# Norm spreads and decay/beta columns as fp32r products of rounded parts and remainders

## The edit

The spread of the norms takes an fp32r right side `npair`: rows 0 to 31 hold the inverted roots rounded to fp32r, rows 32 to 39 their remainders, and the left side `two` has ones in rows i and 32 + i, so one product adds both parts. For this the row pattern `pick` repeats every 32 columns, and the sums of squares come out in rows i and 32 + i. The decay/beta weights are split into `wpair`, 8 rounded columns and 8 columns of remainders for each tile of channels; each is multiplied by `Xl` and `Xh`, and VectorE adds the two groups of 8 columns after the transposes. VectorE makes `wpair` in the step `("ab", 0)`, and `npair` in the step `("root", 0)`.

```diff
--- before.py
+++ after.py
@@ -63,7 +63,7 @@
 
 CON = {}
 _at = 0
-for _n, _w in (("ident", 128), ("ones", 1), ("pick", 15), ("cum_p", 128), ("blk_p", 128), ("strict_p", 128), ("cum_s", 64),
+for _n, _w in (("ident", 128), ("ones", 1), ("pick", 47), ("cum_p", 128), ("blk_p", 128), ("strict_p", 128), ("cum_s", 64),
                ("blk_s", 64), ("strict_s", 64), ("ind_p", 8), ("ind_s", 8), ("lev", 6 * 128), ("lev0t", 128),
                ("invcnt", 64), ("before", 64),
                ("upto", 128), ("slot", 128), ("tok", 3)):
@@ -99,7 +99,7 @@
 
 
         (con, par, X, Xh, Xl, raw, Wh, Wl, wsm, sq, std, rstd, ab, sc, gs, tmp3, gate, posm,
-         gslot, flag, warm, row, TOP) = lay(
+         gslot, flag, warm, row, two, TOP) = lay(
             0, ("con", [128, NCON], f32), ("par", [128, DEPTH, NPAR], f32),
             ("X", [128, KT, T], f32),
             ("Xh", [128, KT, T], f32r), ("Xl", [128, KT, T], f32r),
@@ -113,7 +113,7 @@
             ("tmp3", [128, 3, 3, 4], f32),
             ("gate", [128, 3, NE + 1], f32), ("posm", [128, 3, NE + 1], f32),
             ("gslot", [128, NE], f32), ("flag", [128, 1], mybir.dt.int32), ("warm", [1, 1], f32),
-            ("row", [128, NE], mybir.dt.int32))
+            ("row", [128, NE], mybir.dt.int32), ("two", [128, 8], f32r))
 
         SQAT = sum(size(s) for s in ([1, NCON], [1, DEPTH, NPAR], [1, KT, T], [1, KT, T], [1, KT, T], [1, 3, 2, UNIT],
                                      [1, 3, UNIT], [1, 3, UNIT], [1, KT, 8]))
@@ -140,7 +140,10 @@
             ("yb", [128, 2, T], f32))
 
         gb, dec, uu, wT, vn, tt = XX, YY, XX, T1, NN, yb
+        (wpair, _) = lay(TEMP, ("wpair", [128, 16 * (KT - 1) + WIN], f32r))
+        (npair, _) = lay(TEMP - size([1, 12, NSEQ, SB]) - size([1, 12, SB]) - size([1, H, T]), ("npair", [128, T], f32r))
         (vblk, _) = lay(E3 - size([1, 2, T]) - 4 * size([1, H, 128]), ("vblk", [128, NSEQ, 128], f32))
+        wcols = wpair[:, 0:16 * KT].rearrange("p (k a n) -> p k a n", a=2, n=8)
         (pw, _) = lay(max(E1, E2), ("pw", [128, 2, PB + SEQ], f32))
         (dh, _) = lay(max(E1, E2), ("dh", [128, 3, T], f32r))
         (dl, _) = lay(TEMP + 7 * size([1, H, 128]), ("dl", [128, 3, T], f32r))
@@ -194,6 +197,9 @@
 
         def spread(i):
             return C("ident")[:, i:i + 1].broadcast_to([128, 128])
+
+        def both(i):
+            return two[:, i:i + 1].broadcast_to([128, 128])
 
         def P(l, name, i=0):
             o, _ = PAR[name]
@@ -218,6 +224,7 @@
         qc_done, qt_done, qs_done, sqr_done = sem("qc_done"), sem("qt_done"), sem("qs_done"), sem("sqr_done")
         ssq_done, nrm_root, nrm_inv = sem("ssq_done"), sem("nrm_root"), sem("nrm_inv")
         tails_done = sem("tails_done")
+        two_made, wpair_made, npair_made = sem("two_made"), sem("wpair_made"), sem("npair_made")
         ab_done, ab_copied, ab_act, ab_dve = sem("ab_done"), sem("ab_copied"), sem("ab_act"), sem("ab_dve")
         glu_done, tap_made, tap_added, z_done, d_made = sem("glu_done"), sem("tap_made"), sem("tap_added"), sem("z_done"), sem("d_made")
         ln_sum, ln_cent, ln_sq, ln_sqs = sem("ln_sum"), sem("ln_cent"), sem("ln_sq"), sem("ln_sqs")
@@ -762,7 +769,7 @@
                 for t in range(3):
                     ins = act.activation(ab[0:rows(t), t, :], PS[7][0:rows(t), WIN * t:WIN * t + 8], ACT.Copy)
                 ins.then_inc(ab_copied, 1)
-                act.wait_ge(ab_dve, 2 * l + 1)
+                act.wait_ge(ab_dve, 3 * l + 2)
                 link(act.activation(tmp3[:, 1, :, :], tmp3[:, 0, :, :], ACT.Abs))
                 link(act.activation(tmp3[:, 1, :, :], tmp3[:, 1, :, :], ACT.Exp, scale=-1.0))
                 act.activation(tmp3[:, 1, :, :], tmp3[:, 1, :, :], ACT.Ln, bias=1.0).then_inc(ab_act, 1)
@@ -1127,8 +1134,7 @@
             def eight(at, bank, x_ready, made):
 
                 for k in range(KT):
-                    if x_ready:
-                        pe.wait_ge(aff_done, x_ready + k + 1)
+                    pe.wait_ge(aff_done, x_ready + k + 1)
                     ins = pe.matmul(bank[0:WIN, 0:T], wsm[:, at + 8 * k:at + 8 * k + WIN], X[:, k, :], start=(k == 0),
                                     stop=(k == KT - 1))
                 ins.then_inc(made, 1)
@@ -1142,8 +1148,12 @@
             def ab_part(l, stage):
 
                 if stage == 0:
-                    pe.wait_ge(state_in, 48 * (l + 1))
-                    eight(WAB, PS[6], shifts(l, 1) - KT if l else 0, ab_made)
+                    pe.wait_ge(wpair_made, l + 1)
+                    for k in range(KT):
+                        w = wpair[:, 16 * k:16 * k + WIN]
+                        pe.matmul(PS[6][0:WIN, 0:T], w, Xl[:, k, :], start=(k == 0), stop=False)
+                        ins = pe.matmul(PS[6][0:WIN, 0:T], w, Xh[:, k, :], start=False, stop=(k == KT - 1))
+                    ins.then_inc(ab_made, 1)
                 else:
                     pe.wait_ge(ab_moved, l + 1)
                     by_token(PS[7], ab_done)
@@ -1193,8 +1203,8 @@
                         if h < 2:
                             ins.then_inc(rms_sum, 1)
                 elif name[0] == "n":
-                    pe.wait_ge(nrm_inv, l + 1)
-                    ins = pe.matmul(b[:, 0:T], spread(int(name[1])), rstd[:, :], start=True, stop=True)
+                    pe.wait_ge(npair_made, l + 1)
+                    ins = pe.matmul(b[:, 0:T], both(int(name[1])), npair[:, :], start=True, stop=True)
                 elif name[0] == "b":
                     pe.wait_ge(rms_inv, l + 1)
                     ins = pe.matmul(b[:, 0:T], spread(int(name[1])), rstd[:, :], start=True, stop=True)
@@ -1623,9 +1633,13 @@
             def ab_part(l):
                 a = PAR["dt"][0]
                 dve.wait_ge(ab_copied, l + 1)
+                low = PS[7][:, 0:3 * WIN].rearrange("p (t n) -> p t n", t=3)[:, :, 8:16]
+                dve.tensor_tensor(ab[:, 0:2, :], ab[:, 0:2, :], low[:, 0:2, :], ALU.add)
+                dve.tensor_tensor(ab[0:64, 2, :], ab[0:64, 2, :], low[0:64, 2, :], ALU.add).then_inc(ab_dve, 1)
+                dve.wait_ge(ab_dve, 3 * l + 1)
                 dve.tensor_tensor(tmp3[:, 0, :, :], ab[:, :, 0:4], over(par[:, l, a:a + 4], 3), ALU.add).then_inc(ab_dve, 1)
                 dve.wait_ge(ab_act, 3 * l + 3)
-                dve.wait_ge(ab_dve, 2 * l + 1)
+                dve.wait_ge(ab_dve, 3 * l + 2)
 
                 link(dve.scalar_tensor_tensor(out=tmp3[:, 1, :, :], in0=tmp3[:, 0, :, :], scalar=0.0, in1=tmp3[:, 1, :, :],
                                               op0=ALU.max, op1=ALU.add))
@@ -1635,9 +1649,26 @@
                 link(dve.tensor_scalar(sc[:, 1, :, :], sc[:, 1, :, :], 0.5, 0.5, ALU.mult, ALU.add))
                 dve.tensor_scalar(sc[:, 2, :, :], sc[:, 1, :, :], 0.5, None, ALU.mult).then_inc(ab_dve, 1)
 
+            def weight_pairs(l):
+
+                dve.wait_ge(state_in, 48 * (l + 1))
+                if l:
+                    dve.wait_ge(ab_made, l)
+                else:
+                    dve.wait_ge(con_in, 48)
+                    dve.tensor_tensor(two[:, :], C("ident")[:, 0:8], C("ident")[:, 32:40], ALU.add).then_inc(two_made, 1)
+                dve.memset(wpair[:, 16 * KT:].bitcast(f32), 0.0)
+                link(dve.tensor_copy(wcols[:, :, 0, :], wab[:, :, :]))
+                dve.tensor_tensor(wcols[:, :, 1, :], wab[:, :, :], wcols[:, :, 0, :].bitcast(f32), ALU.subtract)\
+                    .then_inc(wpair_made, 1)
+
             def root(l):
                 dve.wait_ge(nrm_root, l + 1)
                 dve.reciprocal(rstd[:, :], std[:, :]).then_inc(nrm_inv, 1)
+                dve.wait_ge(nrm_inv, l + 1)
+                link(dve.tensor_copy(npair[:, :], rstd[:, :]))
+                dve.tensor_tensor(npair[32:40, :], rstd[32:40, :], npair[32:40, :].bitcast(f32), ALU.subtract)\
+                    .then_inc(npair_made, 1)
 
             summed = [0]
 
@@ -1772,7 +1803,7 @@
 
             def decays_along(l, t):
 
-                dve.wait_ge(ab_dve, 2 * l + 2)
+                dve.wait_ge(ab_dve, 3 * l + 3)
                 if t:
                     dve.wait_ge(*read(l, t - 1, "p1"))
                 dve.tensor_copy(gb[:, :, :], along(sc[:, 0, t, :], 128)).then_inc(gb_made, 1)
@@ -2189,6 +2220,8 @@
                         qact(l, x)
                     elif kind == "glu":
                         glu(l, x)
+                    elif (kind, x) == ("ab", 0):
+                        weight_pairs(l)
                     elif (kind, x) == ("ab", 1):
                         ab_part(l)
                         decays_along(l, 0)
@@ -2248,7 +2281,7 @@
 
     put("ident", (i == j).astype(np.float32))
     put("ones", np.ones((128, 1), np.float32))
-    put("pick", np.tile((np.arange(15) == 7).astype(np.float32), (128, 1)))
+    put("pick", np.tile((np.arange(47) % 32 == 7).astype(np.float32), (128, 1)))
     for p, n, c in (("p", 128, CHUNK), ("s", 64, TS)):
         a, b = i[:n], j[:, :n]
```

## The program it belongs to

```python
D_MODEL, SEQ, DEPTH, DEC_BATCH, DEC_SEQ = 1024, 256, 2, 8, 8     # 256 + 64 = 320 tokens
DN_HEADS, DN_DK, DN_DV, CHUNK = 4, 128, 128, 64

def l2norm(x):
    xf = x.astype(jnp.float32)
    return (xf * lax.rsqrt(jnp.sum(xf * xf, -1, keepdims=True) + L2_EPS)).astype(x.dtype)

def token_mixers(h, ...):
    p = h @ w_in
    ...
    qkv, nb_qkv = causal_depthwise(p[..., QKV_OFF:QKV_OFF + QKV_WIDTH], buf_qkv, w_short)
    qkv = jax.nn.silu(qkv)
    q = l2norm(qkv[..., :DN_QK].reshape(B, T, DN_HEADS, DN_DK)) * (DN_DK ** -0.5)
    k = l2norm(qkv[..., DN_QK:2 * DN_QK].reshape(B, T, DN_HEADS, DN_DK))
    v = qkv[..., 2 * DN_QK:].reshape(B, T, DN_HEADS, DN_DV)
    a_raw = p[..., DNA_OFF:DNA_OFF + DN_HEADS].astype(jnp.float32)
    g = -jnp.exp(a_log.astype(jnp.float32)) * jax.nn.softplus(a_raw + dt_bias.astype(jnp.float32))
    beta = jax.nn.sigmoid(p[..., DNB_OFF:DNB_OFF + DN_HEADS].astype(jnp.float32))
    o, S_new = gated_delta_chunked(q, k, v, g, beta, S0)
    ...
    return mixed @ w_out, ...

def trunk(x, ...):
    for l in range(DEPTH):
        m, ... = token_mixers(x, ...)
        x = layer_norm(DEEPNORM_ALPHA * x + m, ln1_g[l], ln1_b[l])
        f = swiglu(x, ...) if l % 2 == 0 else moe_swiglu(x, ...)      # dense, then top-2 of 8 experts
        x = layer_norm(DEEPNORM_ALPHA * x + f, ln2_g[l], ln2_b[l])
    return x, ...
```

## Baseline

| | |
|---|---|
| median of 3 runs | 1538.08 us (1532.22 to 1538.20) |
| profiled execution: time, span | 1533.28 us, 1531.7 us |
| mean granted TensorE clock | 0.971 |
| TensorE busy | 1429.7 us, 93% |
| VectorE busy | 1105.8 us, 72% |
| ScalarE busy | 890.7 us, 58% |
| GpSimd busy | 298.8 us, 20% |
| data moved | 269.65 MB, mean 176 GB/s |

### One profiled run, no edit

One profiled execution on the slowest core, in us unless ns is written; L12 is line 12 of the kernel. 1 busy time (PEld: TensorE's weight loads), 2 busy tenths in 40 slices (PEclk: granted clock), 3 DMA queues, 4 the chain that ended last, 5 costly groups with the idle time before them and its releaser, 6 DMA issues. The chain is left out here.

```text
span 1531.7 us, 22821 instructions
## 1 busy us (share of the span) xinstructions
PE 1429.7 (93%) x8591; PEld 1300.6 (85%) x8591; DVE 1105.8 (72%) x1542; ACT 890.7 (58%) x1597; POOL 298.8 (20%) x295
## 2 busy tenths in 40 slices
PE   7999899999799999989998989998999999999995
PEld 7889898888699999878898988885788888888883
DVE  6867766759745354388676666696798899889984
ACT  5667686633434244356676766333577687677772
POOL 0057585000000000100475760000400000000001
PEclk9999999999999999999998999999899999999997
DMA  6322224413355355233322244135698998899870
GB/s 264 122 100 83 83 83 116 166 56 104 138 166 180 110 152 158 118 114 114 108 84 83 83 116 166 56 104 196 230 349 331 343 369 330 302 389 354 292 298 36
DMA packets 59078, 269.65 MB, mean 176 GB/s; under 512 B 9233, under 2 KB 9873, under 8 KB 50129
## 3 DMA queue, kind: packets, MB, share of 16 engines
q1 hardware_dynamic: 57552, 263.11, 48.7%
q0 software_dynamic: 1408, 4.99, 0.9%
HBM read 258.21 MB, written 9.86 MB: 175 GB/s over the span
## 5 line engine op out<-in xcount | busy, mean ns | idle before, releaser
L1071 PE MATMUL ps<-Xh,Wl 128*128 128x320 f32 x964 | 326.8, 339 | 20.9 <-DVE Wl L1926 7.8
L2070 DVE TENSOR_TENSOR ml<-mraw,mh 128x1408 fp32r<-128x1408 f32 (+1 forms) x216 | 307.0, 1459 | 35.7 <-ACT mh L954 35.4
L954 ACT ACTIVATE mh<-mraw 128x1408 fp32r<-128x1408 f32 (+1 forms) x216 | 267.4, 1254 | 103.5 <-PE ps L1410 78.9
L581 POOL TENSOR_TENSOR cacc<-cacc,G 128x320 f32<-128x320 f32 x240 | 250.8, 1045 | 280.7 <-ACT G L729 251.9
L1072 PE MATMUL ps<-Xl,Wh 128*128 128x320 f32 x964 | 303.7, 315 | 0.0
L1073 PE MATMUL ps<-Xh,Wh 128*128 128x320 f32 x964 | 303.5, 315 | 0.0
L1931 DVE TENSOR_TENSOR Wl<-raw,Wh 128x1024 fp32r<-128x1024 f32 x137 | 181.5, 1325 | 91.6 <-ACT Wh L658 91.0
L1071 PEld LDWEIGHTS ps<-Xh,Wl 128*128 128x128 f32 x964 | 187.0, 194 | 29.7 <-issue 8.9
L1072 PEld LDWEIGHTS ps<-Xl,Wh 128*128 128x128 f32 x964 | 187.1, 194 | 3.2
L1073 PEld LDWEIGHTS ps<-Xh,Wh 128*128 128x128 f32 x964 | 186.4, 193 | 0.0
L658 ACT ACTIVATE Wh<-raw 128x1024 fp32r<-128x1024 f32 x137 | 143.6, 1050 | 36.6 <-PE ps L1073 29.0
(11 more groups left out here) (351 smaller groups left out, 2844.1 us busy)
## 6 DMA issues: line engine op xcount, KB each, us to landing
mraw<-w_moe SPq DMA_DIRECT2D x128, 704.0 KB, 8.4
raw<-w_mix SPq DMA_DIRECT2D x67, 1024.0 KB, 4.9
mraw<-w_moe SPq DMA_DIRECT2D x88, 512.0 KB, 4.7
fraw<-w_ffn SPq DMA_DIRECT2D x44, 512.0 KB, 3.6
fraw<-w_ffn SPq DMA_DIRECT2D x16, 704.0 KB, 4.1
Ss<-st_delta SPq DMA_DIRECT2D x2, 2048.0 KB, 9.2
o_delta_s<-Ss SPq DMA_DIRECT2D x8, 512.0 KB, 2.8
raw<-w_mix SPq DMA_DIRECT2D x4, 512.0 KB, 4.6
```

Of the source, the lines that this page charges most:

```text
L581: pool.tensor_tensor(cacc[:, i, :], cacc[:, i, :], G[:, 20 + n % 4, :], ALU.add).then_inc(tap_added, 1)
L954: act.activation(mh[:, n % MS, 0:w], mraw[:, n % MRAW, 0:w], ACT.Copy).then_inc(m_hi, 1)
L1071: pe.matmul(out, wl, xh, start=start, stop=False)
L2070: dve.tensor_tensor(ml[:, n % MS, 0:w], mraw[:, n % MRAW, 0:w], mh[:, n % MS, 0:w].bitcast(f32), ALU.subtract).then_inc(m_lo, 1)
```

## Timing with the edit

New time over old: 1.0096, so slower.

| | before | after |
|---|---|---|
| median time | 1537.84 us | 1549.85 us |
| lowest to highest | 1532.22 to 1538.20 us | 1548.31 to 1552.49 us |
| profiled execution: time, span | 1533.28 us, 1531.7 us | 1552.49 us, 1550.9 us |
| TensorE busy | 1429.7 us | 1430.3 us |
| VectorE busy | 1105.8 us | 1107.2 us |

The ratio after to before is 1.0096, 95% interval 1.0066 to 1.0126: the change makes the kernel slower. The medians lie 12 us apart; the ratio, which is not the quotient of the two medians, stands for 15 us (10 to 19). The two profiled executions lie 19.2 us apart, more than the medians, because both kernels vary by some microseconds from one execution to the next. Sizes of a total are therefore taken from the timed runs, and the traces are read for where it goes.

A forecast was written before the change was run, and what follows sets the result against it. TensorE, busy 93% of the span, was taken to bound the kernel. The terms -6.4 - 3.6 + 13.1 + 3 - 2 gave about +4 us on 1538, so 1542 us, range 1533 to 1550.

The forecast's parts named there:

- Step 1: Ahead of the decay/beta product TensorE waits for VectorE's split weights, 5.7 and 7.4 us, 13.1 in all.
- Step 2: Decay/beta product in fp32r takes 2.4 us, not 4.2: 3.6 less over two layers; clock after stalls costs about 3.
- Step 3: Norm spreads on TensorE cost 0.15 us each as fp32r instead of 0.53, giving back about 6.4 us in two layers.
- Step 4: TensorE's later waits in this stage for weights and squares should shrink by some 2 us.
- the way by which the delay was to be absorbed: VectorE and ScalarE get ahead during the stall, before the delta rule, leaving the cheaper products: about 1531 us.

The follow-up runs named there:

- the norm half alone: The whole change with the decay/beta product back in fp32 and only the norm spreads as fp32r pairs, against the kernel before: 1536.75 us, ratio 1.0001.
- its base: The kernel before with GpSimd's convolution-tap additions cut to 160 of 320 columns: 2461.94 us, 1.6035 to the kernel before.

## Looking back

### Why the prediction was wrong in its size

The forecast was +4 us, most likely within half a per cent. The sign and the main mechanism were right; the measured change is +12 us by the medians, and the ratio 1.0096 (1.0066 to 1.0126) stands for 15. The median, 1549.85 us, lies at the very end of the range of 1533 to 1550 us. Of the three outcomes, slower by over 0.5% had a chance of 0.33 and within 0.5% had 0.57. What failed is the saving: 10 us for the two cheaper products and 2 us for later waits were taken off, and the runs show none of it in the time.

**Main cause.** In every layer TensorE waits for the split decay/beta weights, because VectorE makes them only behind the short convolution of unit 3: 4.6 us in the first layer and 7.0 us in the second, 11.6 us together, and then runs most of the product at the lower clock, which costs some 3.6 us in the two layers against the full one (3.95 and about 4.3 us for the product, against 2.3 each). With this half of the change alone the kernel took 1548.0 us against 1534.77, a ratio of 1.0074 (1.0049 to 1.0100). With the same four operations moved ahead by two units, and everything else kept, it was level with the kernel before (1533.9 us, ratio 0.9998, 0.9973 to 1.0023).

**Step 1, the new wait of 13.1 us: right.** It measured 11.6 us; VectorE was done some tenths of a us earlier than forecast (29.22 against 29.9 us). The place of an operation in an engine's program gave it, from the trace before: when TensorE arrives against when VectorE's last operation ahead of it ends.

**Step 2, the cheaper decay/beta product, 3.6 us less, and 3 us of clock against it: right in sum, behind the wait.** The product took 3.95 us in place of 4.1 in the first layer, since most of its 16 products started 0.27 us apart at 1.2 GHz. So it gained about 0.1 us there and, at about 4.3 us, nothing in the second layer: the wait had taken the gain too. With no wait ahead of it it took about 2.3 us at the full clock, 3.5 us less over two layers; but that kernel, with the cheaper spreads as well, was level with the kernel before, so these 3.5 us are not seen in the time either.

**Step 3, the cheaper norm spreads, 6.4 us less: this step failed.** The price was right: in the trace the same fp32r spread takes one distance of 0.15 us from start to start, and the transposes of k are 1.5 us less late than the first product of the delta rule (5.99 against 7.52 us). But with the norm half alone the kernel took as long as before (1536.75 us, ratio 1.0001, 0.9982 to 1.0020). The forecast priced the product and did not ask which wait comes next. Two take the saving back:

- The two operations that make the pair of inverted roots (0.33 and 0.48 us) were called mostly off the path. They stand ahead of a weight remainder that TensorE already waited for: 1.23 us before, 2.28 after, and the clock fell after the longer wait (0.66 in the 5 us from 73 us on, 1.00 in the 5 us from 67 us on before), which made the 18 products behind it 1.5 us longer in the first layer. With the weights split early, the stretch from the first to the last sum of squares of the first layer was 1.7 us shorter than before (55.34 - 22.44 = 32.90 us against 56.54 - 21.96 = 34.58), and that to the first product of the delta rule 0.9 us longer (71.39 - 22.44 = 48.95 against 70.01 - 21.96 = 48.05).
- At the third doubling step a wait of 2.0 us is new. The chain is read here, in the trace after, on ScalarE, VectorE and TensorE in turn:

```profile
115.69 0.51 ACT L735 ACTIVATE G<-cxp,par 128x256 f32<-128x256 f32 x1 [0.53 <-POOL cacc L588]
...
116.69 0.51 ACT L735 ACTIVATE G<-cxp,par 128x256 f32<-128x256 f32 x1 [0.26 <-POOL cacc L588]
117.11 0.34 ACT L736 ACTIVATE G<-cxs,par 128x64 f32<-128x64 f32 x1
117.36 1.04 ACT L665 ACTIVATE Wh<-raw 128x1024 fp32r<-128x1024 f32 x1
```

```profile
118.43 1.35 DVE L1962 TENSOR_TENSOR Wl<-raw,Wh 128x1024 fp32r<-128x1024 f32 x1 [2.30 <-ACT Wh L665]
119.70 0.68 DVE L1900 TENSOR_TENSOR XX<-XX,ps 128x512 f32<-128x512 f32 x1
```

```profile
120.53 1.15 PE L1248 MATMUL ps<-XX,NT 128*128 128x128 f32 x8 [2.02 <-DVE XX L1900]
```

ScalarE rounds the next weights only behind convolution taps that wait for GpSimd's additions, VectorE adds to `XX` only behind the remainder of those weights, and TensorE waits for `XX`. TensorE comes earlier relative to this chain than before, and stands. With GpSimd's additions halved the wait was gone. From the first sum of squares to the fourth doubling step the cheaper products with the early split were then worth 0.8 us more in the first layer and 3.9 us more in the second, in single traces; the whole kernel took 2.2 us less than its base, inside the noise. So this chain is shown to make that wait, and not shown to be all that keeps the saving back.

**Step 4, later waits for weights and squares that shrink by 2 us: wrong.** None of them shrank. The longest wait for squares went from 0.85 to 1.11 us and that for weights from 1.23 to 2.28: the other engines did not get ahead while TensorE stood. ScalarE waited 6.4 us for the decay/beta product to end, 1.2 us before the change, and only then went on to the next weights, and VectorE waited 5.6 us for those weights. In the 16 us from 29 us on VectorE was busy for 5.59 and ScalarE for 6.30. This also closes the way by which the delay was to be absorbed, forecast at about 1531 us; the savings alone, 6.4 + 3.6, would have given 1528.

The sum as measured: 11.6 us of waits for the pair, about 0 from the cheaper decay/beta product at the low clock, and about 0 from the norm half and the later waits, against 12 by the medians and 15 by the ratio. In the traces of the norm half alone and of the early split the eight spreads of a layer give back 3.1 us, while the root and the third doubling step together take 3 us of waits (1.05 and 2.0) and up to 3 us more where the clock falls behind them. What stays open is how the missing saving divides in time between the root, the tap chain and the wait of about 3 us for VectorE's `kT` ahead of the transposes of k, 2.7 us before: making the pair of roots later removed the longer wait for weights, and a wait of 1.6 us for ScalarE's `eg` came in its place, without a gain in time (1536.32 us, ratio 1.0011). Between the two profiled executions 2.8 us arise at the start of the expert stage (products at 1081.88 and 1120.76 us before, 1098.32 and 1140.01 after), at a granted clock of 0.79 against 0.94 from 1081 to 1130 us; the cause was not looked for.

### What to carry to other kernels

Where a change makes a new operand on another engine, look up in the trace before when that engine ends what stands ahead of it in its program, and when the consumer arrives; 0.6 us of work cost 11.6 us of waits here through its place, and with the work two units earlier that loss was gone. Price a saving on the busiest engine only up to the next wait in the same stage, and where the busiest engine already waits for another, read more work on that other engine as work on the path: 0.8 us of it lengthened the wait by 1.05 us here. Here a wait of 4.6 us on TensorE took the gain of the cheaper product behind it too, since that product ran at the lower clock: 3.95 us instead of 2.3.

### What the runs showed of the hardware

An fp32 product of 320 columns cost 0.53 us (a spread, in the trace before) and an fp32r one 0.15 us, a ratio of 3.6. The Trainium skill (FP8 and Floating Point Precision, section TensorE Precision Notes) says that true fp32 makes four passes through the array; the ratio here agrees roughly, and the trace shows two records, which the forecast took for two passes.

Whether the clock fell after a wait of 2.0 us differed from one place to the next, even within one kernel. At `t3` of the first layer the wait was 2.0 us in four kernels; from 110 to 130 us the granted clock was 0.91 in the whole change and in the one with the early split, and 1.00 with the norm half alone and with the pair of roots made later. In the second layer, from 768 to 788 us and with the same wait, it was the other way round: 1.00 in the whole change and 0.91 with the norm half alone. The rows are the whole change and the norm half in the first layer, then the whole change in the second:

```profile
110.00:130.00 20.00, 17.98 (x124) 17.74 (x123) 13.26 (x17) 14.73 (x41) 17.14 (x18) 0.91 0.31 105
```

```profile
110.00:130.00 20.00, 17.97 (x135) 17.73 (x134) 13.67 (x17) 15.65 (x42) 17.56 (x18) 1.00 0.29 103
```

```profile
768.00:788.00 20.00, 17.98 (x135) 17.74 (x134) 12.86 (x19) 16.80 (x47) 17.42 (x17) 1.00 0.26 95
```

Likewise the fall behind the transposes of k, there in the kernel before after a wait of 2.7 us (0.86 from 84 to 94 us), was absent in the whole change after a wait of 3.0 us in the same place (1.00 from 88 to 98 us): the lateness went from 5.99 us to 4.45 us within that stretch (82.80 to 88.79 for the transposes of k, 87.44 to 91.89 for those of v). One fall is worth about 1.5 us.

GpSimd's additions reach further than the waits read here. With half of them left out the first transposes behind the second layer, ahead of the expert stage, start at 1046.26 us in place of 1065.64 in the kernel before: 19.4 us earlier, in one trace of each. No run with whole sums and a shorter chain shows what of this could be had.
